# Scan factors made one chunk earlier, GpSimd's table products started later, six staging places for state outputs, conv's LayerNorm at nine chunks a tile

## Chip, cores and metric

One Trainium2 chip runs the same program on its 8 cores, each on its own slice of the batch (one prompt sequence and 16 sample sequences). The time is device microseconds of the slowest core. Engines are named as in the profile: PE is TensorE, DVE VectorE, ACT ScalarE, POOL GpSimd, SP SyncE.

## What is computed

One layer of a decoder with two parallel token mixers, an S5 state space model (SSM) and a conformer convolution, over 2192 tokens a core. Cut to what matters here:

```python
proj = x @ w_in + b_in                    # ssm_u | glu (two halves) | gate_a | gate_b
y, h_re, h_im = s5_scan(u, ...)           # h = abar * h + bbar @ u ; y = Re(c h) + d * u
z = gelu(y); pa = (z * sigmoid(z @ w_glu + b_glu)) @ w_a_out
cv = causal_depthwise_conv(hist, conv_w) + conv_b          # width 31
cv = silu(layer_norm(cv, conv_ln_g, conv_ln_b)); pb = cv @ w_b_out + b_b_out
mix = (gate_a * pa + gate_b * pb) @ w_o + b_o
x = layer_norm(ALPHA * x + mix); x = layer_norm(ALPHA * x + ff(x))
```

h_re and h_im after the last token are outputs too. The SSM is cut into blocks of 8 tokens: the factors abar to the powers 1 to 8 give tables (named WPE, then WTE, then winsc in HBM) that turn u into a block's contribution to the state, and the state is then carried over the blocks.

## The kernel before

The order of every engine's work is written out by hand; engines meet only at semaphores. Tokens are five tiles of 440 (the last 432). The stages come in this order, and tables give the place of side work by stage and chunk: G0, G1 (GLU projections of tiles 0 and 1, 8 chunks each, a chunk being two groups of 8 matmuls), U0 (16 chunks of ssm_u for tiles 0 and 1), G2 to G4, U1 (32 chunks), C (40 chunks of the convolution), GB, BO, GA (40 chunks each: gate_b, w_b_out, gate_a), SO (64 chunks, j = chunk // 8: the SSM's output), and then the dense stages WG, AO, WO and the feed-forward. Six PSUM banks turn in a fixed order, so PE needs the bank of six uses ago to be emptied.

- Set-up on DVE has five parts, placed by SET_UP: `pre_angle`, `pre_abar`, `pre_pow` (powers, in PW), `pre_bb` (BBR, BBI) and `pre_scan` (30 small operations: the factor tables ARP and AI2P of the scan). `pre_bb` releases POOL, which makes eight pairs of table products, e8 = 0 to 7, real and imaginary (three TENSOR_TENSORs each, L1110 to L1112, into TA or TAX by turns). ACT pads each pair into WPE (PRE_B_PAD, four ACTIVATEs), PE transposes it in two banks (PRE_B_PE, L1194), ACT and DVE copy the two banks to WTE, SP stores it.
- A product for e8 waits until the pad of e8 - 2 has read the buffer, and a pad for e8 until the transposes of e8 - 2 are done.
- Conv's LayerNorm (`conv_ln`, `conv_stats`) runs beside the chunks n = 0 to 79 of GB and BO. For a tile: squares on DVE (LN_SQ), sums by PE in two banks of their own (LN_ST), a square and a root on ACT (LN_ST, LN_SQRT), the reciprocal on DVE (`rstd`), two DVE operations for each of 8 channel groups (LN_NORM) and 8 SiLUs on ACT (LN_SILU). Tile t + 1's squares and sums share buffers with tile t's, so its chain follows behind. BO chunk 4t (n = 40 + 4t) needs all of tile t's SiLUs. In BO, DVE also empties each chunk's bank (L2139) ahead of that n's LayerNorm work. GB's banks are emptied by ACT (sigmoid).
- State outputs: after SO chunks 3, 7, ... 39, ten times. `state_out` on DVE copies a piece into LNA, PE transposes it (L1417), DVE copies it to the staging OST (L2071) and SP sends it out (L1008). Two places of OST turn, so the copy waits for the DMA of two before. PE's transpose waits for the LNA copy, which stands behind the former OST copy on DVE.
- In SO, PE reads XJ and HJ of block j from three slots; SP's load for j + 2 is sent when j - 1 is done (L881, L883). POOL's casts of the glu weights wait for chunk 31.

Of the kernel before, what the change touches and what calls it, by code (L numbers as in the profile page):

```python
# [149 lines left out]
NTI = 5  # L150
# [5 lines left out]
LAST = NTI - 1  # L156
# [42 lines left out]
ENTRY_TR = {("G0", 5): 5, ("G0", 6): 6, ("G0", 7): 7, ("G1", 4): 8, ("G1", 5): 9, ("G1", 6): 10, ("G1", 7): 11,  # L199
            ("G2", 3): 12, ("G2", 4): 13, ("G2", 5): 14, ("G3", 2): 15, ("G3", 3): 16, ("G3", 4): 17}  # L200

SET_UP = {("G0", 0): 0, ("G0", 3): 1, ("G0", 5): 2, ("G0", 7): 3, ("G1", 1): 4}
PRE_B_PAD = {("G1", 0): 0, ("G1", 2): 1, ("G1", 4): 2, ("G1", 6): 3, ("U0", 0): 4, ("U0", 4): 5, ("U0", 8): 6, ("U0", 12): 7}
PRE_B_PE = {("G1", 1): 0, ("G1", 3): 1, ("G1", 5): 2, ("G1", 7): 3, ("U0", 2): 4, ("U0", 6): 5, ("U0", 10): 6, ("U0", 14): 7}

U_TILES = [(0, 1), (2, 3, 4)]
U_PER = [2, 1]
# [33 lines left out]
RES_AFTER = [range(0, 3), range(3, 6), range(6, 10), range(10, 13), range(13, 17)]
# [95 lines left out]
def build():  # L337
# [37 lines left out]
    PE, ACT, DVE, POOL, SP = nc.tensor, nc.scalar, nc.vector, nc.gpsimd, nc.sync  # L375
# [16 lines left out]
    OST = K.sb("OST", [128, 2, 128], F32)  # L392
# [48 lines left out]
    BC2 = K.sb("BC2", [128, D], F32)  # L441
# [10 lines left out]
    SCR = K.sb("SCR", [128, 2, 256], F32)  # L452
# [72 lines left out]
    PS = PSUM_g.__enter__()  # L525
# [145 lines left out]
    def dma(name):  # L671
        return Dma(nc, name)
# [19 lines left out]
    AT = {}  # L692
# [70 lines left out]
    def sp_program():  # L763
# [206 lines left out]
        for k in range(40):  # L970
# [735 lines left out]
    def dve_program():  # L1706
# [350 lines left out]
        def state_out(i):  # L2057
            ri, g4 = divmod(i, 5)
            b = BANK["ss", 0, i]
            DVE.wait_ge(*G_SCAN.at(LAST, 1))  # L2060
            if g4 < 4:
                ncol = 128
                DVE.tensor_copy(out=LNA[:, 0:128].rearrange("p (s q) -> p s q", q=32),
                                in_=H0S[:, :, ri, 4 * g4:4 * g4 + 4].rearrange("p q s -> p s q")).then_inc(*D_SST.inc(0, i))
            else:
                ncol = 32
                DVE.tensor_copy(out=LNA[:, 0:32], in_=HCAR[:, :, ri]).then_inc(*D_SST.inc(0, i))
            DVE.wait_ge(*P_SS.at(0, i))
# [142 lines left out]
        for kind, i in WO_F1:  # L2211
# [18 lines left out]
            elif kind == "tr":  # L2230
                n = 128 * len(ROWS_OF[i])
# [150 lines left out]
```

## Time and profile before

| | us |
|---|---|
| median of 3 runs (range) | 1549.08 (1548.23 to 1552.72) |
| the profiled execution, its time | 1551.72 |
| its span, slowest core (all 8: 1523.8 to 1550.7) | 1550.7 |
| busy of core 7: PE, DVE, ACT, POOL | 1289.2, 891.6, 468.3, 396.1 |

The profile is of core 7. The time of an execution holds about 1 us around the span. "[x <-E t L]" behind a row is idle time of the row's engine just before it and who ended it.

### The profile page before, as it was taken

What the parts mean: (1) busy time and instruction counts of PE and PEld (TensorE: products, weight loads), DVE (VectorE), ACT (ScalarE), POOL (GpSimd) and SP (SyncE); (2) the same over time, 40 slices, a digit from 0 to 9 for tenths busy, and PEclk for the clock granted to TensorE, in tenths of its full rate; (3) what the DMA queues carried; (4) which work ended last, traced back from release to release, by engine and by line L of the source; (5) the groups of instructions that cost most, each with busy time, mean ns of one, the idle gap of its engine ahead of it and who ended that gap; (6) DMA issues with size and microseconds to landing.
All of it is one profiled execution on the core that took longest, in us unless ns stands there. A gap on an engine that the chain in (4) does not pass through costs nothing.

```text
span 1550.7 us, 30035 instructions; the slowest of 8 cores (1523.8 to 1550.7 us)
## 1 busy us (share of the span) xinstructions
PE 1289.2 (83%) x11094; PEld 708.7 (46%) x11094; DVE 891.6 (57%) x1646; ACT 468.3 (30%) x835; POOL 396.1 (26%) x607
## 2 busy tenths in 40 slices
PE   2747888777467977899669998898999999999994
PEld 2325744365344533455444554444445545544442
DVE  5676477627445778875105698876332342335776
ACT  2335433222123575146544100223103203202221
POOL 5356266554868820000000000000000000001333
PEclk8878899888778989999889999999999999999997
DMA  8746633268886311264692253002204103203112
GB/s 169 173 93 145 169 120 93 89 194 272 229 244 222 66 40 27 62 182 148 203 221 59 68 157 88 1 28 55 55 0 78 33 1 70 41 1 81 55 68 82
DMA packets 67196, 162.15 MB, mean 105 GB/s; under 512 B 15199, under 2 KB 40991, under 8 KB 58701
## 3 DMA queue, kind: packets, MB, share of 16 engines
q1 hardware_dynamic: 59277, 109.67, 23.4%
q0 software_dynamic: 5040, 36.93, 13.5%
q10 hardware_dynamic: 2736, 13.63, 2.7%
q8 instruction: 91, 1.49, 0.4%
q14 instruction: 52, 0.43, 0.1%
HBM read 159.86 MB, written 38.72 MB: 128 GB/s over the span
## 4 chain that ended last, share of the span: by engine, by line
PE 58%; DVE 16%; DMA 9%; issue 7%; SPq 4%; ACT 4%; POOL 1%; DVEq 1%; ACTq 0%; POOLq 0%
PE PS L1226 20%; PE PS L1244 16%; PE PS L1235 8%; PE PS L1425 4%; PE PS L1258 3%; DMA WSL<-winsc 2%; SPq L871 2%; PE PS L1308 2%; DMA W<-wall 1%; DMA X<-sgsc 1%; PE PS L1283 1%; DMA nre_s<-OST 1%; DMA nim_s<-OST 1%; DVE R L2220 1%; SPq L831 1%
## 5 line engine op out<-in xcount | busy, mean ns | idle before, releaser
L1244 PE MATMUL PS<-WSL,H 128*128 128x512 bf16 x1088 | 244.3, 382 | 9.5 <-DVE H L2178 9.5
L1039 POOL DMA_DIRECT2D WSL<-wall x26 | 14.6, 560 | 795.7 <-PE PS L1244 314.6
L1483 ACT ACTIVATE H<-PS,VECS 128x432 bf16<-128x432 f32 (+1 forms) x160 | 98.4, 623 | 315.1 <-PE PS L1226 315.1
L1235 PE MATMUL PS<-XB,WSL 128*128 128x440 bf16 (+1 forms) x800 | 164.6, 364 | 24.4 <-DMA W<-wall 8.4
L1244 PEld LDWEIGHTS PS<-WSL,H 128*128 128x128 bf16 x1088 | 106.7, 98 | 141.0 <-issue 15.3
L2252 DVE TENSOR_TENSOR R<-PS,R 128x512 f32<-128x512 f32 x136 | 93.9, 691 | 128.0 <-PE PS L1244 127.4
L2178 DVE TENSOR_TENSOR H<-H 128x432 bf16<-128x432 bf16 (+1 forms) x160 | 69.9, 446 | 131.2 <-ACT H L1483 130.8
L1226 PE MATMUL PS<-X,WSL 128*128 128x432 bf16 (+1 forms) x640 | 126.5, 361 | 5.6 <-DVE X L2234 5.6
L1235 PEld LDWEIGHTS PS<-XB,WSL 128*128 128x128 bf16 x800 | 78.7, 100 | 102.3 <-issue 38.1
L1226 PE MATMUL PS<-X,WS 128*128 128x432 bf16 (+1 forms) x640 | 119.6, 347 | 0.0
L1235 PE MATMUL PS<-XB,W 128*128 128x440 bf16 (+1 forms) x480 | 105.3, 375 | 5.7 <-DVE GL L1946 5.7
L1226 PEld LDWEIGHTS PS<-X,WSL 128*128 128x128 bf16 x640 | 64.3, 101 | 66.3 <-issue 14.8
L1308 PE MATMUL PS<-X,WSL 128*32 128x440 bf16 (+1 forms) x1280 | 73.7, 380 | 21.9 <-DMA X<-sgsc 19.6
L1226 PEld LDWEIGHTS PS<-X,WS 128*128 128x128 bf16 x640 | 62.6, 98 | 55.0
L1258 PE MATMUL PS<-XB,WSL 128*32 128x220 bf16 (+1 forms) x2048 | 73.8, 308 | 10.1 <-issue 9.8
L1226 PE MATMUL PS<-CVN,WSL 128*128 128x440 bf16 (+1 forms) x320 | 64.5, 363 | 14.9 <-ACT CVN L1483 13.2
L1235 PEld LDWEIGHTS PS<-XB,W 128*128 128x128 bf16 x480 | 49.3, 103 | 55.1 <-issue 20.2
L1258 PEld LDWEIGHTS PS<-XB,WSL 128*32 128x32 bf16 x2048 | 61.1, 106 | 19.9 <-issue 11.7
L1048 POOL TENSOR_TENSOR XH<-XH,SCR 128x160 f32<-128x160 f32 (+2 forms) x112 | 63.2, 564 | 16.3 <-POOL XH L1047 0.4
L1244 PE MATMUL PS<-WSL,MX 128*128 128x512 bf16 x272 | 64.3, 378 | 0.0
L1047 POOL TENSOR_TENSOR XH<-XH,SCR 128x160 f32<-128x160 f32 (+2 forms) x112 | 58.7, 524 | 16.1
L1425 PE MATMUL PS<-ZT,WSL 128*128 128x440 bf16 (+1 forms) x320 | 61.7, 353 | 0.7 <-ACT ZT L1482 0.7
(220 smaller groups left out, 2000.5 us busy)
## 6 DMA issues: line engine op xcount, KB each, us to landing
WSL<-wall POOLq DMA_DIRECT2D x26, 1024.0 KB, 8.8
WSL<-winsc ACTq DMA_DIRECT2D x11, 1024.0 KB, 8.5
X<-gsc SPq DMA_DIRECT2D x32, 303.0 KB, 6.7
XS<-xp SPq DMA_DIRECT2D x15, 512.0 KB, 10.7
R<-xp SPq DMA_DIRECT2D x15, 512.0 KB, 6.6
yp<-R SPq DMA_DIRECT2D x15, 512.0 KB, 2.6
X<-gsc SPq DMA_DIRECT2D x32, 220.0 KB, 6.9
WA<-winsc SPq DMA_DIRECT2D x5, 1024.0 KB, 5.9
```

The costliest lines, as they stand in the source:

```text
L871: SP.dma_start(out=xv[s:128:4, :, o:o + n], in_=src).then_inc(*x4_in[part][c % 2].inc())
L1047: step(POOL.tensor_tensor(out=x, in0=x, in1=m1, op=ALU.add))
L1048: step(POOL.tensor_tensor(out=x, in0=x, in1=m2[:, :, ::-1, :], op=ALU.add))
L1226: ins = MM(PS[:, b, 0:nt], lhsT=wm[:, kc, o4 * 128:(o4 + 1) * 128], rhs=rhs[:, kc, :], start=(kc == 0), stop=(kc == 7))
L1235: ins = MM(shifts(b, t), lhsT=wm[:, kc, o4 * 128:(o4 + 1) * 128], rhs=x[:, kc], start=(kc == 0), stop=(kc == 7))
L1244: ins = MM(PS[:, b, :], lhsT=cols(act, 128 * r, 128)[:, kc, :], rhs=wm[:, kc, :], start=(kc == 0 and bias is None), stop=(kc == 7))
L1258: ins = MM(PS[32 * s:32 * s + 32, b, qq * n:(qq + 1) * n], lhsT=wmat("in", q // 16)[:, kc, 32 * (q % 16):32 * (q % 16) + 32], rhs=view(XB, ...
L1308: ins = MM(PS[op, b, ns:nt], lhsT=lhsT, rhs=xv[:, jj, TOK0[t] + 4 * g:TOK0[t] + 4 * g + npr], start=(g == 0 and t < LAST), stop=(g == 7), ...
L1425: ins = MM(PS[:, b, 0:NT_OF[t]].rearrange("p (t k) -> p t k", t=TC), lhsT=wm[:, kc, 128 * (oc % 4):128 * (oc % 4) + 128], rhs=zt(t)[:, kc] ...
L1483: return ACT.activation(out=out, in_=in_, func=func, bias=bias, scale=scale)
L2178: TTm(out=h, in0=h, in1=h, op=ALU.mult).then_inc(*D_HD.inc(q, k))
L2252: TTm(out=half(r, h), in0=PS[:, BANK["f2", q, 2 * r + h], :], in1=half(r, h), op=ALU.add).then_inc(*D_F2.inc(q, 2 * r + h))
```

## The change

SET_UP puts `pre_scan` at G0 chunk 6, ahead of `pre_bb` (G0, 7), where it stood at G1 chunk 1 before. The pads and transposes of table e8 = 0 go from G1, 0 and 1 to G1, 2 and 3 and those behind follow closer, so that e8 = 7 ends at U0, 12 (14 before) and the pad is in four cases only one chunk ahead of its transpose. State outputs turn in six places: the two of OST and four in SCR (POOL's scratch of the scan, done by then), which lies where row table BC2 is loaded later, so that BC2's load waits for the last six DMAs. The LayerNorm tables have 9 chunks a tile in place of 11.

```diff
-SET_UP = {("G0", 0): 0, ("G0", 3): 1, ("G0", 5): 2, ("G0", 7): 3, ("G1", 1): 4}
-PRE_B_PAD = {("G1", 0): 0, ("G1", 2): 1, ("G1", 4): 2, ("G1", 6): 3, ("U0", 0): 4, ("U0", 4): 5, ("U0", 8): 6, ("U0", 12): 7}
-PRE_B_PE = {("G1", 1): 0, ("G1", 3): 1, ("G1", 5): 2, ("G1", 7): 3, ("U0", 2): 4, ("U0", 6): 5, ("U0", 10): 6, ("U0", 14): 7}
+SET_UP = {("G0", 0): 0, ("G0", 3): 1, ("G0", 5): 2, ("G0", 6): 4, ("G0", 7): 3}
+PRE_B_PAD = {("G1", 2): 0, ("G1", 4): 1, ("G1", 6): 2, ("U0", 0): 3, ("U0", 3): 4, ("U0", 6): 5, ("U0", 8): 6, ("U0", 11): 7}
+PRE_B_PE = {("G1", 3): 0, ("G1", 5): 1, ("G1", 7): 2, ("U0", 1): 3, ("U0", 4): 4, ("U0", 7): 5, ("U0", 9): 6, ("U0", 12): 7}
...
-LN_SQ |= {11 * t + 6 + i: (t + 1, range(4 * i, 4 * i + 4)) for t in range(4) for i in range(2)}
-LN_ST = {11 * t + 4: t for t in range(NTI)}
+LN_SQ |= {9 * t + 6 + i: (t + 1, range(4 * i, 4 * i + 4)) for t in range(4) for i in range(2)}
+LN_ST = {9 * t + 4: t for t in range(NTI)}
...
-LN_NORM |= {50: (LAST, (0, 1)), 51: (LAST, (2, 3)), 52: (LAST, (4, 5)), 53: (LAST, (6,)), 54: (LAST, (7,))}
-LN_SILU = {11 * t + 17: (t, range(8)) for t in range(4)}
+LN_NORM |= {42 + i: (LAST, cs) for i, cs in enumerate(((0, 1), (2, 3), (4, 5), (6,), (7,)))}
+LN_SILU = {9 * t + 15: (t, range(8)) for t in range(4)}
...
+    def ost(i):
+
+        i = i % 6
+        return OST[:, i] if i < 2 else SCR[:, (i - 2) // 2, 128 * (i % 2):128 * (i % 2) + 128]
...
-                row_load(BC2, 2, "ln1_g")
+                row_load(BC2, 2, "ln1_g", *(AT["ost", i] for i in range(4, 10)))
...
-            if i >= 2:
-                DVE.wait_ge(*AT["ost", i - 2])
-            DVE.tensor_copy(out=OST[0:ncol, i % 2, :], in_=PS[0:ncol, b, 0:128]).then_inc(*D_SS.inc(0, i))
+            if i >= 6:
+                DVE.wait_ge(*AT["ost", i - 6])
+            DVE.tensor_copy(out=ost(i)[0:ncol, :], in_=PS[0:ncol, b, 0:128]).then_inc(*D_SS.inc(0, i))
```

In the order of instructions the lines of the changed kernel stand five higher from L722 on (L1946 is now L1951). First place, DVE from chunk 6 of G0, before (GL<-PS is a chunk's GLU, XB the entry transposes' copy, L1859 the first of `pre_bb`):

```order
L1726 BN_AGGR MV<-ST 128x2
L1946 SCALAR_TENSOR_TENSOR GL<-PS,VECS,SG 128x440
L1753 TENSOR_SCALAR XB<-PS,VECS 128x4x32 x4
L1724 BN_STATS ST<-XS 128x6
L1725 BN_STATS ST<-XS 128x6
L1726 BN_AGGR MV<-ST 128x2
L1859 TENSOR_TENSOR TA<-BRE,SM 128x512
```

The same place now (the 30 operations of `pre_scan` begin with the first copy to ARP and end with the copy PS<-AI2P):

```order
L1731 BN_AGGR MV<-ST 128x2
L1838 COPY ARP<-PW 128x32
L1839 COPY AI2P<-PW 128x32
L1842 TENSOR_TENSOR PT<-ARP,PW 128x32
...
L1853 COPY PS<-ARP 128x64
L1853 COPY PS<-AI2P 128x64
L1951 SCALAR_TENSOR_TENSOR GL<-PS,VECS,SG 128x440
L1758 TENSOR_SCALAR XB<-PS,VECS 128x4x32 x4
L1729 BN_STATS ST<-XS 128x6
L1730 BN_STATS ST<-XS 128x6
L1731 BN_AGGR MV<-ST 128x2
L1864 TENSOR_TENSOR TA<-BRE,SM 128x512
```

The whole of `pre_scan` now stands ahead of the copies that G1 waits for and ahead of `pre_bb`. Second place, PE from the start of G1, before (L1194 are a table's transposes, L1179 the entry's):

```order
L1235 MATMUL PS<-XB,WSL 128x440 x8
L1235 MATMUL PS<-XB,W 128x440 x8
L1235 MATMUL PS<-XB,WSL 128x440 x8
L1235 MATMUL PS<-XB,W 128x440 x8
L1194 MATMUL PS<-IDB,WPE 128x128 x16
L1235 MATMUL PS<-XB,WSL 128x440 x8
L1235 MATMUL PS<-XB,W 128x440 x8
L1235 MATMUL PS<-XB,WSL 128x440 x8
L1235 MATMUL PS<-XB,W 128x440 x8
L1194 MATMUL PS<-IDB,WPE 128x128 x16
```

And now:

```order
L1240 MATMUL PS<-XB,WSL 128x440 x8
L1240 MATMUL PS<-XB,W 128x440 x8
L1240 MATMUL PS<-XB,WSL 128x440 x8
L1240 MATMUL PS<-XB,W 128x440 x8
L1240 MATMUL PS<-XB,WSL 128x440 x8
L1240 MATMUL PS<-XB,W 128x440 x8
L1240 MATMUL PS<-XB,WSL 128x440 x8
L1240 MATMUL PS<-XB,W 128x440 x8
L1199 MATMUL PS<-IDB,WPE 128x128 x16
L1240 MATMUL PS<-XB,W 128x440 x16
```

The first table's transposes went from behind chunk 1 to behind chunk 3, and the second's from behind chunk 3 to behind chunk 5. Third place, ACT in GB around the third tile's root, before (G<-PS are the sigmoids that empty GB's banks, LNA the square and the root, CVN<-LN the eight SiLUs):

```order
L1483 ACTIVATE G<-PS,VECS 128x432 x2
L1483 ACTIVATE G<-PS,VECS 128x440 x7
L1482 ACTIVATE LNA<-PS 128x440
L1483 ACTIVATE G<-PS,VECS 128x440
L1482 ACTIVATE LNA<-LNA 128x440
L1483 ACTIVATE G<-PS,VECS 128x440
L1483 ACTIVATE CVN<-LN,VECS 128x440 x8
```

And now:

```order
L1488 ACTIVATE G<-PS,VECS 128x432 x4
L1488 ACTIVATE G<-PS,VECS 128x440 x3
L1487 ACTIVATE LNA<-PS 128x440
L1488 ACTIVATE G<-PS,VECS 128x440
L1487 ACTIVATE LNA<-LNA 128x440
L1488 ACTIVATE G<-PS,VECS 128x440
L1488 ACTIVATE CVN<-LN,VECS 128x440 x8
```

Seven sigmoids stand between two tiles' SiLUs and the next square where nine stood; the rest of the row is the same.

## Rows read from the trace of the kernel before

**Rows 1.** Page, part 4: the chain that ended last, by engine.

```profile
PE 58%; DVE 16%; DMA 9%; issue 7%; SPq 4%; ACT 4%; POOL 1%; DVEq 1%; ACTq 0%; POOLq 0%
```

**Rows 2.** Waits of PE, whole span: us in total, times, longest.

```profile
PE PS L1226 <- ACT CVN L1483: 13.2, 2, 8.6
...
PE PS L1342 <- DVE OST L2071: 11.2, 1, 11.2
PE PS L1417 <- DVE LNA L2063: 11.0, 3, 6.0
...
PE PS L1235 <- ACT G L1483: 8.2, 2, 5.1
```

**Rows 3.** Timeline of PE, G1 and U0: start, duration, instructions, idle before.

```profile
86.59 3.09 PE L1235 MATMUL PS<-XB,WSL 128*128 128x440 bf16 x8 [1.73 <-DVE XB L1753]
...
101.21 1.87 PE L1194 MATMUL PS<-IDB,WPE 128*128 128x128 bf16 x16 [6.45 <-ACT WPE L1482]
...
122.33 1.01 PE L1194 MATMUL PS<-IDB,WPE 128*128 128x128 bf16 x8 [9.85 <-DVE WTE L1873]
...
144.50 3.57 PE L1258 MATMUL PS<-XB,WSL 128*32 128x220 bf16 x142 [0.34 <-DVE GL L1946]
...
191.19 1.65 PE L1235 MATMUL PS<-XB,WSL 128*128 128x440 bf16 x8
```

**Rows 4.** Timeline of DVE, G0 to G1.

```profile
75.36 0.19 DVE L1714 TENSOR_TENSOR PW<-PT 128x32 f32<-128x32 f32 x1
...
104.31 0.18 DVE L1833 COPY ARP<-PW 128x32 f32<-128x32 f32 x1
...
112.29 1.03 DVE L1839 TENSOR_TENSOR PT<-ARP,PW 128x32 f32<-128x32 f32 x1
...
121.50 0.69 DVE L1873 COPY WTE<-PS 128x1024 bf16<-128x1024 bf16 x1 [0.17 <-DVE PS L1848]
```

**Rows 5.** Timeline of POOL in G1: first products of e8 = 0 and e8 = 1.

```profile
92.45 1.05 POOL L1110 TENSOR_TENSOR TA<-BBR,PW 128x512 f32<-128x512 f32 x1 [16.76 <-DVE BBI L1864]
...
99.69 1.06 POOL L1110 TENSOR_TENSOR TAX<-BBR,PW 128x512 f32<-128x512 f32 x1
```

**Rows 6.** Timeline of ACT: the pads of one table, U0.

```profile
146.97 2.56 ACT L1482 ACTIVATE WPE<-TA 64x512 bf16<-64x512 f32 x4
```

**Rows 7.** Timeline of PE, GB and BO, at three of its four waits.

```profile
559.71 12.06 PE L1235 MATMUL PS<-XB,WSL 128*128 128x440 bf16 x64
574.86 6.26 PE L1235 MATMUL PS<-XB,WSL 128*128 128x440 bf16 x24 [3.10 <-ACT G L1483]
...
616.54 7.73 PE L1226 MATMUL PS<-CVN,WSL 128*128 128x440 bf16 x32 [8.62 <-ACT CVN L1483]
628.86 18.69 PE L1226 MATMUL PS<-CVN,WSL 128*128 128x432 bf16 x88 [4.59 <-ACT CVN L1483]
```

**Rows 8.** Timeline of DVE, GB: first use of the sums of tiles 2 and 3.

```profile
560.66 0.61 DVE L2025 SCALAR_TENSOR_TENSOR LNA<-PS,LNA 128x440 f32<-128x440 f32 x1 [4.35 <-ACT LNA L1482]
...
584.89 0.62 DVE L2025 SCALAR_TENSOR_TENSOR LNA<-PS,LNA 128x440 f32<-128x440 f32 x1 [6.79 <-ACT LNA L1482]
```

**Rows 9.** The chain in order of time, SO: start, duration, what.

```profile
758.64 10.16 DMA nre_s<-OST
...
774.88 16.26 DMA nim_s<-OST
```

**Rows 10.** Windows, SO: length, busy PE, PEld, DVE, ACT, POOL, clock, DMA share, GB/s.

```profile
738.60:805.80 67.20, 41.41 (x971) 31.71 (x971) 6.75 (x29) 30.35 (x74) 1.26 (x3) 0.80 0.80 223
...
738.50:748.50 10.00, 6.74 (x183) 4.68 (x186) 2.81 (x12) 8.18 (x18) 0.00 (x0) 0.88 0.52 185
...
781.00:786.00 5.00, 0.00 (x0) 0.00 (x0) 0.00 (x0) 0.02 (x1) 0.00 (x0) 0.77 1.02 158
```

**Rows 11.** DMA issues, 738.5 to 805 us: count, KB each, median us to landing.

```profile
HJ<-hbsc SPq DMA_DIRECT2D x5, 550.0 KB, 9.3
...
WSL<-wall POOLq DMA_DIRECT2D x2, 1024.0 KB, 17.2
```

More of the change, by code:

```diff
@@ L231 @@
 LN_SQ = {i: (0, (2 * i, 2 * i + 1)) for i in range(4)}
-LN_SQ |= {11 * t + 6 + i: (t + 1, range(4 * i, 4 * i + 4)) for t in range(4) for i in range(2)}
-LN_ST = {11 * t + 4: t for t in range(NTI)}
-LN_SQRT = {11 * t + 5: t for t in range(NTI)}
-LN_RQ = {5: 0} | {11 * t + 5: t for t in range(1, NTI)}
-LN_NORM = {11 * t + n: (t, cs) for t in range(4) for n, cs in ((8, (0, 1)), (9, (2,)), (10, (3, 4)), (11, (5,)), (15, (6,)), (16, (7,)))}
-LN_NORM |= {50: (LAST, (0, 1)), 51: (LAST, (2, 3)), 52: (LAST, (4, 5)), 53: (LAST, (6,)), 54: (LAST, (7,))}
-LN_SILU = {11 * t + 17: (t, range(8)) for t in range(4)}
+LN_SQ |= {9 * t + 6 + i: (t + 1, range(4 * i, 4 * i + 4)) for t in range(4) for i in range(2)}
+LN_ST = {9 * t + 4: t for t in range(NTI)}
+LN_SQRT = {9 * t + 5: t for t in range(NTI)}
+LN_RQ = {9 * t + 5: t for t in range(NTI)}
+LN_NORM = {9 * t + n: (t, cs) for t in range(4) for n, cs in ((8, (0, 1)), (9, (2,)), (10, (3, 4)), (11, (5,)), (13, (6,)), (14, (7,)))}
+LN_NORM |= {42 + i: (LAST, cs) for i, cs in enumerate(((0, 1), (2, 3), (4, 5), (6,), (7,)))}
+LN_SILU = {9 * t + 15: (t, range(8)) for t in range(4)}
 LN_SILU |= {n + 1: (LAST, cs) for n, (t, cs) in LN_NORM.items() if t == LAST}
@@ L662, in build @@
     D_SET, G_SET = sig("d_set", 5), sig("g_set", 4)
-    S_ID, S_ZR, S_FR, S_BB, S_AR = range(5)
+    S_ID, S_ZR, S_FR, S_AR, S_BB = range(5)
     S_ONES, S_ZERO, S_DT, S_MAG = range(4)
@@ L677, in build @@
     y_out = dma("y_out")
-    ost_out = [dma("ost_out0"), dma("ost_out1")]
+    ost_out = [dma(f"ost_out{i}") for i in range(6)]
     xh_in = [dma(f"xh_in{sl}") for sl in range(3)]
@@ L1007, in sp_program @@
                 dst = (nre_s, nim_s)[ri][128 * g4:128 * (g4 + 1), :] if g4 < 4 else (nre_p, nim_p)[ri]
-                SP.dma_start(out=dst, in_=OST[0:ncol, i % 2, :]).then_inc(*ost_out[i % 2].inc())
-                AT["ost", i] = ost_out[i % 2].last()
+                SP.dma_start(out=dst, in_=ost(i)[0:ncol, :]).then_inc(*ost_out[i % 6].inc())
+                AT["ost", i] = ost_out[i % 6].last()
             if k == 48:
```

## Prediction

> **What bounds the kernel now.** The chain of work that ended last is 58% PE, 16% DVE and 9% DMA [rows 1]. So the kernel is PE's row of work, plus the places where PE stands still, and I read PE's list of waits next, then the timelines around the waits that this change can touch. There are three such places, on all cores alike, so I work on core 7, the slowest.
>
> In G1 PE waits twice for the first tables: 6.45 us for the pads and 9.85 us for DVE's copy to WTE [rows 3]. The reader should see why the second is so long: DVE is in `pre_scan` from 104.31 until the copy at 121.50, 17.2 us for 30 small operations, and one that takes 0.19 us at 75.36 takes 1.03 us at 112.29 [rows 4]. At 75.36 POOL stands idle; from 92.45 on it makes products, one operation after the other [rows 5]. DVE and POOL get in each other's way.
>
> In GB and BO PE waits 8.2 us for sigmoids behind the SiLUs and 13.2 us for the SiLUs of the last two tiles [rows 2, 7].
>
> In SO PE waits 11.0 us for LNA copies and 11.2 us for a bank that a copy to OST holds [rows 2]; behind both stand output DMAs that landed up to 10.16 and 16.26 us after their issue, and they are the chain itself [rows 9].
>
> **G0 to U0: the factors and the tables.** Removed: `pre_scan` from G1, chunk 1. Added: the same 30 operations in G0, chunk 6, where POOL has nothing to do until `pre_bb` is through. At 0.2 us each [rows 4] that is 6 us in place of 17.2. They are not free: behind them on DVE stand the copies to XB for which PE starts G1 at 86.59 [rows 3], and `pre_bb`, for which POOL starts at 92.45 [rows 5]. So G1 starts at 92.6 and POOL at 98.4.
>
> From there PE runs four chunks. The first costs 5.0 us at the low clock level (a group of 8 takes 3.09 us there against 1.65 at the high one [rows 3]), the others 3.1, so PE asks for the first table at 107. POOL needs 99.69 - 92.45 = 7.24 us a table [rows 5]: the first is ready at 105.6, its last pads end at 108.4 with ACT's root of that chunk ahead of them. PE waits some 1.5 us and has the first transposes behind it at 109.5. Before it was past the second table's transposes, and so at the same chunk 4, at 123.3 [rows 3]. G1's other four chunks take the 21.2 us that they took from there to 144.50, less 2 us for the low clock after the 9.85 us wait, so U0 starts near 128.7, 15.8 us sooner.
>
> In U0 the pad now stands one chunk ahead of its transposes for e8 = 3, 5 and 6. A chunk lasts 1.6 us (64 matmuls at the pace of the 142 in 3.57 us [rows 3]), and ACT must empty a bank (0.8) and pad (2.56 [rows 6]): PE waits about 1.8, 1.8 and 0.8 us. U0 lasts 46.7 us [rows 3] with 26 us of its own matmuls, so there are gaps already that such waits can fall on, and I take 2 us of new loss. POOL's eighth table is ready at 98.4 + 8 x 7.24 = 156.3; PE asks for it at U0, 12, some 33 us into U0, near 162. POOL just keeps up. **Sum: 14 us** (G2 starts at 177 where it started at 191.19). Bounds: 18, if the gaps hide the new waits, and 7, if `pre_scan` and the pads lose 7 us more. What follows (scan steps, POOL's carry, stores, loads) is released by this work and moves with it.
>
> The Trainium skill (SBUF — State Buffer, "Who interferes with whom") says that a VectorE instruction with two SBUF inputs contends with a GpSimd instruction that reads SBUF and that one of them blocks for the other's whole length. The rows agree: 1.03 us is the length of one POOL product. By that rule `pre_scan` alone in G0 costs what its own 30 operations cost, and the sum is the same.
>
> **GB and BO: nine chunks a tile.** No instruction is added; PE has less to do between one tile's sums and the next. PE needs 12.06 us for 8 chunks [rows 7], 13.6 for nine, and 3 for the sums, 16.6 in all. DVE uses tile 2's sums at 560.66 and tile 3's at 584.89, 24.2 us later, and is idle for 6.79 of that [rows 8]: it has 17.4 us of work a tile. So DVE and not PE becomes the pace. ACT is no faster: PE runs 8 chunks from 559.71 and waits 3.10 until 574.86, since the sigmoid that it needs stands behind a root, eight SiLUs and four table loads [rows 7]; that 15.1 us stays, and behind it now come one chunk and the sums in place of three and the sums. I get 19 us a tile from tile 2 on. Tile 1 is held by DVE and POOL as before; tile 2's sums come 4 us sooner, tile 3's 10, the last tile's 12.5.
>
> Not all of this reaches PE. The last tile's 16 DVE operations stand behind BO's copies, about 3.1 us a chunk against PE's 1.5, and PE's banks come back at that pace for six chunks. Chunk 56, which starts at 628.86 after 4.59 us of waiting [rows 7], starts near 620.5. **Sum: 8 us**, against the 21.4 of the four waits. Bounds: 13 (the two SiLU waits of 13.2 gone and nothing for them) and 2 (ACT's blocking hits PE at each of four tiles and the clock with it).
>
> **SO: six places.** State output 6 waits for output 0, 9 for 3. Outputs 0 to 5 wait for none. Of the DMAs that held the chain, the one of 10.16 us is issued at 758.64; output 9's copy is due no sooner than 765, so the waits behind both DMAs of [rows 9] fall away. The 22.2 us of waits [rows 2] go from this place. What is late next is the loading: SO's DMA engines are busy at 0.80 over its 67.2 us, and at 1.02 while PE stands still [rows 10]. So 53.8 us of DMA work remain. The first 10 us run at 0.52, before anything changes, and 4.8 us of idle DMA stay there. That leaves 67.2 - 53.8 - 4.8 = 8.6 us to win if everything must land within SO. The row tables for the later gains need not; they were sent when output 9 was out and may now trail behind. I take **10 us**. Bounds: 3 and 22 (all waits gone, the loads keeping up). BC2's wait for six DMAs has the first 24 chunks of WG as cover.
>
> The Trainium skill (DMA: Bandwidth & Descriptors, "Issuing engines are not separate DMA queues") says that DMAs issued from any engine run on the same 16 DMA engines and interleave. This speaks against the change: POOL's glu casts wait for chunk 31, which now comes 12 us sooner, in the middle of the loads of blocks 5 to 7. The casts took 17.2 us to land among such loads, HJ 9.3 [rows 11]. By the rule the gain is the 8.6 us of the DMA share, not 22, and the total 1518.
>
> **Total.** 14 + 8 + 10 = 32 us. The profiled execution took 1551.7 us (span 1550.7), so 1519.7; it lay 2.6 us above the median of the runs, so **1517 us**. Less than 0.3% (4.6 us) either way is what a measurement of this kernel cannot tell from no change.
>
> **Rivals.**
> - *SO's waits only change their name* (17%). The casts and loads are as saturated at 1.02 [rows 10] as before and PE waits for XJ and HJ, or for instructions, as long as it waited for OST. SO gives 1 to 3 us: total 24, 1525. For it: the DMA share. Against it: the 20% in which the engines had nothing to do.
> - *The loads keep up* (12%): SO gives 20, total 42, 1507. For it: HJ landed 9.3 us after its issue in the median [rows 11], and each block is sent for two blocks ahead.
> - *The tables become the bound* (8%). POOL starts 6 us later and has 6 us of slack at its eighth table. If its products take 8.2 us a table, since ACT's pads hold the buffers, PE waits in U0 and the first place gives 7: 1524. For it: three pads one chunk ahead. Against it: 7.24 us a table while DVE ran beside it.
> - *Slower: the LayerNorm's pace takes PE's clock away* (3%). With ACT and DVE both full, PE would wait a little every few chunks of GB and BO and stay at the low level, where a group of 8 costs 1.44 us more (3.09 against 1.65 [rows 3]). GB and BO have 80 groups. The point from which it decides is 23 groups, 33 us, which eat the whole gain; 30 groups cost 43 us and give 1560. Against it: 12.06 us for the 8 groups behind tile 2's sums [rows 7], 1.51 each, shows the high level a few groups behind a wait.
> - *The change does nothing that counts* (2%), since the waits at the three places are others' slack: 1549. Against it: the output DMAs are on the chain itself.
>
> **Numbers.** My forecast has 58%, with a range of its own of 1510 to 1524 from the inner part of the bounds. Adding the bounds, the best is 18 + 13 + 22 = 53 (1496) and the worst 7 + 2 + 3 = 12 (1537); neither end is likely in all three places at once. The range of 1502 to 1532 takes in the first three rivals and leaves out the last two and the tails. Faster by over 0.3%: 95%; within 0.3%: 3%; slower: 2%.
>
> **What would show each step.** Right: `pre_scan` takes 5 to 7 us; PE's start of G1 comes 5 to 7 us later; the wait for WTE is gone and U0 starts 13 to 18 us sooner; PE has no wait for CVN; tile 3's sums are used 19 to 20 us after tile 2's; no DVE wait for an output DMA in SO; SO lasts 55 to 60 us with a DMA share of 0.9 or more. Wrong: long waits for WPE in U0; waits of PE for G at all four tiles; an SO of 65 us, in which PE waits for XJ, HJ or for issue; or one of 46.

## The result: faster by 0.67%, a third of what was predicted

The changed kernel takes 1540.14 us in the median of five executions (the kernel before: 1549.08). The ratio of the two is 0.9933, with a 95% interval of 0.9912 to 0.9955: 10 us less, between 7 and 14. One of the five executions was disturbed by a lower clock on one die and stands outside the ratio, and the profiled execution of kernel 2 below was disturbed on both dies, so its stages stand in brackets and no reading rests on them. Predicted were 1517 us and a range from 1502 to 1532.

The slowest core of the profiled execution (1536.16 us) is now core 3, with a span of 1535.1 us. Spans of single cores differ by 25 us within one execution, before and after, so I compare no single core but stages: each is the time from the start of its first matmul to that of the next stage, in the median over the eight cores, worked out from the two traces.

```
stage                                       before   after   difference
start to the first matmul of U0              144.3   129.7    -14.6
U0                                            46.3    53.2     +6.9
G2 to G4                                     106.4   106.7     +0.3
U1                                            68.2    67.0     -1.2
convolution                                  127.8   129.3     +1.5
GB, BO to the second table for SO            159.2   164.3     +5.1
from there to SO                              74.8    74.8      0.0
SO                                            67.2    60.8     -6.4
behind SO, to the end                        739.8   739.9     +0.1
sum                                                             -8.3
```

The tables for SO (`pre_c`, eight of them) are made in BO and GA; the second one's first matmul stands behind chunk 34 of BO. The expectations below call them the tables for GA.

So the first place gives 7.7 us, the second costs 5.1, the third gives 6.4. The 7.7 us are uncertain by some us: kernel 3 below does up to GB what the kernel before does, and is through U0 at 185.8 us, where the kernel before needs 190.6.

**G0 to U0.** These are PE's timeline rows on core 3 (start, duration, instructions, in brackets the idle time ahead of them and its releaser); [rows 3] answer to them.

```profile
93.87 3.09 PE L1240 MATMUL PS<-XB,WSL 128*128 128x440 bf16 x8 [8.31 <-DVE XB L1758]
...
111.15 1.05 PE L1199 MATMUL PS<-IDB,WPE 128*128 128x128 bf16 x16 [2.51 <-ACT WPE L1487]
...
130.81 3.20 PE L1263 MATMUL PS<-XB,WSL 128*32 128x220 bf16 x128 [0.34 <-DVE GL L1951]
136.08 1.10 PE L1199 MATMUL PS<-IDB,WPE 128*128 128x128 bf16 x16 [2.07 <-ACT WPE L1487]
...
144.53 1.41 PE L1263 MATMUL PS<-XB,WSL 128*32 128x220 bf16 x51 [2.28 <-issue]
...
153.65 1.56 PE L1199 MATMUL PS<-IDB,WPE 128*128 128x128 bf16 x16 [1.19 <-ACT WPE L1487]
...
161.51 1.05 PE L1199 MATMUL PS<-IDB,WPE 128*128 128x128 bf16 x16 [0.97 <-ACT WPE L1487]
...
177.91 4.83 PE L1263 MATMUL PS<-XB,WSL 128*32 128x220 bf16 x127 [5.85 <-issue]
185.99 0.28 PE L1263 MATMUL PS<-XB,WSL 128*32 128x220 bf16 x4 [3.24 <-issue]
```

G1 starts later, the first transposes wait 2.5 us, and U0 starts at 130.81 on this core. Then U0 is full of small waits: WPE three times, and five times (0.62 to 5.85 us) for nothing that the profile shows. Such waits were there before as well, on core 7 five of 9.8 us in all in U0 and U1 (up to 400 us), the longest 3.7 us:

```profile
PE PS L1258 <- issue: 9.8, 5, 3.7
```

Idle time is not all that U0 lost. Windows of U0 on core 3, before and now (stretch, length, busy time and count of PE, weight loads, DVE, ACT and POOL, granted clock, DMA share, GB/s):

```profile
141.80:188.88 47.08, 34.18 (x1153) 30.96 (x1154) 18.79 (x36) 22.09 (x41) 18.07 (x17) 0.94 0.62 169
130.81:186.33 55.52, 38.13 (x1168) 34.16 (x1169) 19.52 (x37) 25.37 (x46) 27.29 (x25) 0.88 0.67 168
```

PE is busy 4 us longer, for 16 transposes more and at a lower granted clock. DVE's rows show the first and the last of `pre_scan`'s operations, at 85.85 and 91.23, and POOL's row the start of the tables.

```profile
85.85 0.20 DVE L1838 COPY ARP<-PW 128x32 f32<-128x32 f32 x1
...
91.23 0.26 DVE L1853 COPY PS<-AI2P 128x64 f32<-128x64 f32 x1
```

```profile
99.74 1.05 POOL L1115 TENSOR_TENSOR TA<-BBR,PW 128x512 f32<-128x512 f32 x1 [27.81 <-DVE BBI L1869]
```

**GB and BO.** PE's list of waits on core 3, from 500 to 660 us (total, times, longest):

```profile
PE PS L1240 <- ACT G L1488: 10.4, 3, 6.9
PE PS L1231 <- DVE G L2144: 7.7, 6, 4.2
PE PS L1218 <- DVE G L2144: 4.0, 1, 4.0
PE PS L1231 <- ACT G L1488: 2.9, 1, 2.9
```

No wait for CVN is left, where [rows 2] had 13.2 us. In BO there are waits for DVE's copies to G instead, the longest two 4.2 and 4.0 us. DVE's timeline there:

```profile
622.47 0.91 DVE L1890 MEMSET KWE<- 128x1024 f32 x1 [0.16 <-issue]
...
625.12 2.39 DVE L2144 SCALAR_TENSOR_TENSOR G<-PS,VECS,G 128x432 bf16<-128x432 f32 x4
633.28 0.43 DVE L1723 TENSOR_SCALAR BBI<-BBI 128x512 f32<-128x512 f32 x1 [5.77 <-DMA BBI<-cim]
...
642.46 3.01 DVE L2144 SCALAR_TENSOR_TENSOR G<-PS,VECS,G 128x440 bf16<-128x440 f32 x5 [0.24 <-DVE CSE L1918]
```

DVE stands still for 5.77 us for the load of the imaginary part `cim`, on which the tables for SO rest (`pre_c_ready`, second part), and the copies that empty PE's banks queue behind it. The DMA issues of 620 to 634 us on core 3 (KB, us from issue to landing), and those of 630 to 650 us on core 7 of the kernel before:

```profile
WSL<-wall POOLq DMA_DIRECT2D x1, 1024.0 KB, 8.7
BBR<-cre SPq DMA_DIRECT2D x1, 256.0 KB, 7.0
BBI<-cim SPq DMA_DIRECT2D x1, 256.0 KB, 7.6
```

```profile
BBR<-cre SPq DMA_DIRECT2D x1, 256.0 KB, 2.6
BBI<-cim SPq DMA_DIRECT2D x1, 256.0 KB, 2.9
```

The same load takes 7.6 us in place of 2.9. GpSimd sends the 1 MB of GA's first weights as soon as PE is through chunk 19 of BO. Before, this came 2.4 us behind `cre`, on core 0 of that trace at 641.5 against 639.1; now it comes 1.6 us ahead of it, at 615.3 against 616.9. The order turned round on all eight cores.

**SO.** PE's waits on core 3 between 734 and 796 us, the DMA share of the stage, and its loads. Columns of the windows: stretch, length, busy time (count) of PE, weight loads, DVE, ACT and POOL, granted clock, DMA share, GB/s.

```profile
PE PS L1347 <- DMA HJ<-hbsc: 10.9, 3, 7.2
PE PS L1347 <- issue: 3.8, 1, 3.8
PE PS L1422 <- DVE LNA L2068: 2.4, 1, 2.4
```

```profile
734.10:744.10 10.00, 6.75 (x187) 4.75 (x190) 2.91 (x13) 8.19 (x18) 0.00 (x0) 0.85 0.56 187
744.10:795.10 51.00, 35.36 (x793) 26.61 (x786) 3.86 (x17) 22.08 (x56) 1.30 (x3) 0.76 0.97 257
734.10:795.10 61.00, 42.10 (x972) 31.36 (x972) 6.76 (x29) 30.27 (x74) 1.30 (x3) 0.78 0.90 246
```

```profile
XJ<-usc SPq DMA_DIRECT2D x5, 550.0 KB, 10.9
HJ<-hbsc SPq DMA_DIRECT2D x5, 550.0 KB, 12.6
```

OST and the output DMAs are gone from the list. HJ came in their place: it lands 12.6 us after its issue where it took 9.3 [rows 11]. Behind the first 10 us the DMA engines are busy at 0.97.

### The profile page after: what moved, and what is told of

It is laid out like the page before. It is cut to its first block, busy times and chain, and to the rows that moved or that the text cites. A ratio compares the mean times of both kernels' runs of the same rounds, so it can differ in the third digit from the quotient of the medians.

```text
span 1535.1 us, 30042 instructions; the slowest of 8 cores (1509.6 to 1535.1 us)
## 1 busy us (share of the span) xinstructions
PE 1286.7 (84%) x11094; PEld 703.3 (46%) x11094; DVE 880.6 (57%) x1646; ACT 469.3 (31%) x836; POOL 397.1 (26%) x607
## 4 chain that ended last, share of the span: by engine, by line
PE 62%; DVE 14%; DMA 9%; issue 7%; ACT 5%; SPq 3%; DVEq 0%; POOL 0%; ACTq 0%; POOLq 0%
PE PS L1231 20%; PE PS L1249 16%; PE PS L1240 9%; PE PS L1430 4%; PE PS L1263 4%; DMA WSL<-winsc 3%; PE PS L1313 3%; DMA HJ<-hbsc 2%; DMA W<-wall 1%; PE PS L1288 1%; DVE R L2225 1%; SPq L836 1%; ACT CVN L1488 1%; ACT L1488 1%; SPq L876 1%
## 5 line engine op out<-in xcount | busy, mean ns | idle before, releaser
L1249 PE MATMUL PS<-WSL,H 128*128 128x512 bf16 x1088 | 248.0, 386 | 7.9 <-DVE H L2183 7.9
L1044 POOL DMA_DIRECT2D WSL<-wall x26 | 14.6, 564 | 792.6 <-PE PS L1249 314.6
L1240 PE MATMUL PS<-XB,WSL 128*128 128x440 bf16 (+1 forms) x800 | 162.8, 360 | 35.5 <-ACT G L1488 10.6
L1240 PEld LDWEIGHTS PS<-XB,WSL 128*128 128x128 bf16 x800 | 77.6, 99 | 112.2 <-issue 46.7
L1240 PE MATMUL PS<-XB,W 128*128 128x440 bf16 (+1 forms) x480 | 100.0, 361 | 5.7 <-DVE GL L1951 5.7
L1263 PE MATMUL PS<-XB,WSL 128*32 128x220 bf16 (+1 forms) x2048 | 69.9, 295 | 14.6 <-issue 14.2
L1313 PE MATMUL PS<-X,WSL 128*32 128x440 bf16 (+1 forms) x1280 | 70.6, 365 | 13.3 <-DMA X<-sgsc 11.7
L1263 PEld LDWEIGHTS PS<-XB,WSL 128*32 128x32 bf16 x2048 | 58.0, 102 | 23.9 <-issue 17.4
```

Of the source, the lines that this page charges most:

```text
L1240: ins = MM(shifts(b, t), lhsT=wm[:, kc, o4 * 128:(o4 + 1) * 128], rhs=x[:, kc], start=(kc == 0), stop=(kc == 7))
L1249: ins = MM(PS[:, b, :], lhsT=cols(act, 128 * r, 128)[:, kc, :], rhs=wm[:, kc, :], start=(kc == 0 and bias is None), stop=(kc == 7))
L1263: ins = MM(PS[32 * s:32 * s + 32, b, qq * n:(qq + 1) * n], lhsT=wmat("in", q // 16)[:, kc, 32 * (q % 16):32 * (q % 16) + 32], rhs=view(XB, ...
L1313: ins = MM(PS[op, b, ns:nt], lhsT=lhsT, rhs=xv[:, jj, TOK0[t] + 4 * g:TOK0[t] + 4 * g + npr], start=(g == 0 and t < LAST), stop=(g == 7), ...
```

## Experiments

Each ratio is that of a kernel's executions to those of the kernel before on the same chip, with its 95% interval. Since cores differ so much, a second number stands beside it: the mean span of all eight cores, less that of the kernel before, with its 95% half-width, worked out from the same executions. A stage is measured as in the table above.

```
kernel                        ratio   interval          mean span    U0    GB..   SO
1  factors and tables alone   0.9937  0.9895 to 0.9979  -10.6 +-2.9  51.9  159.1  65.5
2  six places alone           0.9991  0.9949 to 1.0032   -5.7 +-2.6 (45.4  161.1  61.6)
3  nine chunks alone          1.0025  0.9987 to 1.0062   +3.6 +-2.4  44.0  164.8  66.6
4  whole, wall behind cim     0.9873  0.9821 to 0.9925  -21.8 +-1.3  53.9  159.2  60.9
5  4 with two places          0.9882  0.9832 to 0.9932  -15.7 +-3.3  52.0  159.3  67.6
6  4, memsets on GpSimd       0.9808  0.9751 to 0.9866  -24.8 +-3.2  50.4  152.3  61.3
7  4, pads two ahead          0.9897  0.9847 to 0.9947  -17.8 +-3.9  49.9  159.9  61.3
8  4, history later           0.9824  0.9771 to 0.9877  -26.8 +-3.3  47.9  158.8  61.8
9  whole again                0.9921  0.9893 to 0.9949  -13.9 +-2.3  51.1  164.9  61.0
10 4 again                    0.9884  0.9861 to 0.9907  -19.0 +-3.1  51.0  158.6  60.4
11 4, casts later             0.9887  0.9864 to 0.9910  -22.2 +-2.2  51.3  159.3  57.9
12 4 + 6 + 8                  0.9809  0.9784 to 0.9833  -28.7 +-2.7  47.1  152.6  61.1
13 12, LayerNorm at eleven    0.9858  0.9823 to 0.9893  -21.4 +-2.8  49.1  158.1  61.5
14 12, LayerNorm at ten       0.9830  0.9794 to 0.9865  -24.7 +-3.3  48.1  151.4  61.8
15 12 + 11                    0.9797  0.9759 to 0.9835  -28.8 +-2.8  46.7  152.7  59.1
16 12 again                   0.9846  0.9792 to 0.9900  -24.4 +-4.7  47.4  152.5  60.7
```

GB.. is the stretch from GB's first matmul to the second table for SO. Kernels 1 to 4 shared their runs of the kernel before, and so did 5 to 8, 9 to 12 and 13 to 16.

**1 to 3: each part by itself.** 1 has the edit of `SET_UP`, `PRE_B_PAD`, `PRE_B_PE` and the two names S_AR and S_BB, 2 that of `ost_out`, `ost` and the waits that go with them, 3 that of the `LN_` tables; all as in the change, on the kernel before.

> The kernel before with the change in G0 to U0 alone (factors in G0, tables a chunk later). Theory of what the two traces show: U0 starts 14 us sooner, and U0 gives 7 of it back, so 6 to 8 us faster than before, near 1542. The prediction's own term: 14 us faster, 1535. Rival: in the whole change this place gave nothing, since what the cores won here was lost again to transfers before the convolution: within 2 us of before.

> The kernel before with the six places for state outputs alone. Theory: SO is 6 us shorter in the median of the cores, as in the two traces (67.2 to 60.8), and the time falls by 5 to 7 us, near 1543. The prediction's term: 10 us. Rival: the waits only change their name, 1 to 3 us. In SO PE waits for HJ and no longer for OST or LNA behind an output DMA.

> The kernel before with conv's LayerNorm at nine chunks a tile alone. Theory: PE reaches chunk 24 of BO 8 us sooner and loses 9 us at the first two places where DVE prepares the tables for GA, so the time is within 3 us of before, perhaps slower by 1 to 5 (1550 to 1554). The prediction's term: 8 us faster, 1541. In the trace DVE waits 6 us for the load of the imaginary part, since the weight load of GpSimd is sent ahead of it.

U0 is 5.6 us longer with 1 and the stretch 5.6 us longer with 3, as in the whole change. For 2 the mean span says 6 us; its stage is read from kernel 5 below. By the mean spans the three make -12.7 us, the whole -13.9 (kernel 9), so they add up within their uncertainty. Of the ratios those of 2 and 3 can't be told from no change. The mean span gives kernel 1 10.6 us, more than the 7.7 of the two traces and less than the 14 predicted. The price of 3 shows in DVE's wait for `cim` on core 0 (total, times, longest):

```profile
DVE BBI L1718 <- DMA BBI<-cim: 6.8, 1, 6.8
```

**4 and 10: is it the load ahead of `cim`?** One wait more for GpSimd:

```diff
-        cast("s0", ("in", 6), P_BO.at(0, 19))
+        cast("s0", ("in", 6), P_BO.at(0, 19), AT["c"])
```

> The whole change, and GpSimd's load of GA's first weights in BO waits until the loads of the real and the imaginary part have landed. Theory (the 1 MB weight load takes the DMA engines from the 256 KB load): DVE's wait for it falls from 6.3 us to under 1, PE's two waits of 4.2 and 4.0 us to about 2 in all, and the time is 5 to 7 us below the whole change, near 1534. Rival (DVE's backlog and its 4.5 us of memsets are the loss, the load only lies beside them): 0 to 2 us, 1538 to 1540.

> The whole change as it stands, beside the three kernels after it, so that they can be compared with it on one chip. 0.993 of before, as at first.

> The whole change with the weight load behind the imaginary part, once more and now beside the whole change. Theory: 5 to 7 us below it (0.989), of which 4.7 in BO up to chunk 24 and 1.4 behind it. The first time it read 0.987. Rival: that the whole change read 0.993 and this 0.987 came from two chips and not from the kernels; then they are within 2 us here.

The stretch falls from 164.3 and 164.9 us (whole, twice) to 159.2 and 158.6 (twice), 5.1 and 6.3 us. In the runs side by side the ratio falls from 0.9921 to 0.9884, 5.7 us (the intervals just overlap), and the mean span by 5.1. DVE's wait and the load on core 2 of the first:

```profile
620.06 0.43 DVE L1723 TENSOR_SCALAR BBI<-BBI 128x512 f32<-128x512 f32 x1 [1.12 <-DMA BBI<-cim]
```

```profile
WSL<-wall POOLq DMA_DIRECT2D x1, 1024.0 KB, 9.4
...
BBR<-cre SPq DMA_DIRECT2D x1, 256.0 KB, 2.7
BBI<-cim SPq DMA_DIRECT2D x1, 256.0 KB, 3.0
```

The order of the loads is the cause of this part. The rival, that DVE's backlog is the whole loss, falls. But on all cores PE still waits 5 us ahead of the first table, so the backlog is a part.

**5: the six places, on that kernel.** `ost_out`, `ost` and the waits as before.

> The whole change with the weight load behind the imaginary part (the experiment before), but with two places for state outputs as before. Theory (the six places are worth the 6 us by which SO is shorter in every trace that has them): SO takes 66 to 67 us and not 61, and the time lies 5 to 7 us above the same kernel with six, near 0.991 to 0.992 of before. Rival (the six places are worth 1 to 2 us in the time, as the run with them alone read, since the stages behind SO give it back): within 2 us of it, 0.988.

SO takes 67.6 us and not 60.9 or 60.4 (kernels 4 and 10). By the mean span the places are worth 3 to 6 us (-15.7 against -21.8 and -19.0, on other chips). The ratios, 0.9882 against 0.9873 and 0.9884, can't tell. That the slowest core gains as much as the stage is not shown.

**6: the rest of BO's loss.** GpSimd clears the four buffers, behind its first load in GB:

```diff
+        for h in range(2):
+            POOL.wait_ge(*AT["hb", LAST, h])
+        for buf, n in ((BBP, 2048), (CP0, 2048), (CSE, 4096), (KWE, 2048)):
+            ins = POOL.memset(view(buf, 0, [(1, n)]).bitcast(F32), 0.0)
+        ins.then_inc(*G_SET.inc(0, S_CLR))
...
-                for buf, n in ((BBP, 2048), (CP0, 2048), (CSE, 4096), (KWE, 2048)):
-                    ins = DVE.memset(view(buf, 0, [(1, n)]).bitcast(F32), 0.0)
-                dv(ins)
+                DVE.wait_ge(*G_SET.at(0, S_CLR))
```

> As the kernel with the weight load behind the imaginary part, and the four memsets ahead of the tables for GA are made by GpSimd in GB and not by DVE in BO. Theory (what is left of BO's loss is DVE's backlog, of which the memsets are 5.3 us): PE's wait ahead of the first of these tables falls from 5 us to near 0 and the time by 4 to 5 us, 0.984 of before. Rival (the load of the imaginary part is late by itself, since it is sent when the buffer is free and takes 3 to 8 us): PE waits as long, 0.987. A second rival: the memsets collide with DVE's LayerNorm in GB and BO comes no sooner, 0.987 to 0.990.

The stretch falls by 6.9 us to 152.3, more than the 5.3 us that the memsets last. `cre` and `cim` are also sent some 6 us sooner behind GB's start, and DVE has no idle time for them on core 0. Both rivals fall.

**7 and 8: what U0 gives back.** 7 moves pads and transposes, 8 moves GpSimd's load of the history from behind the last pad to behind its first scan (`scan_carry(0, 0)`), some 50 us later.

```diff
-PRE_B_PAD = {..., ("U0", 0): 3, ("U0", 3): 4, ("U0", 6): 5, ("U0", 8): 6, ("U0", 11): 7}
-PRE_B_PE = {..., ("U0", 1): 3, ("U0", 4): 4, ("U0", 7): 5, ("U0", 9): 6, ("U0", 12): 7}
+PRE_B_PAD = {..., ("U0", 0): 3, ("U0", 2): 4, ("U0", 5): 5, ("U0", 8): 6, ("U0", 11): 7}
+PRE_B_PE = {..., ("U0", 2): 3, ("U0", 4): 4, ("U0", 7): 5, ("U0", 10): 6, ("U0", 13): 7}
```

> As the kernel with the weight load behind the imaginary part, and in U0 each pad stands two or three chunks ahead of its transposes again (transposes at 2, 4, 7, 10 and 13). Theory (of the 7 us that U0 gives back 4 are these waits): PE's waits for WPE in U0 fall from 6 us to under 2, U0 takes 46 us and not 49.8, and the time falls by 3 to 4 us, 0.985. Rival (they cost nothing, since PE would stand still for instructions or for the weights of the state input anyway): U0 is shorter, the stages behind it longer, 0.987.

> As the kernel with the weight load behind the imaginary part, and GpSimd's 1.2 MB load of the history stands behind its first scan of G2 and not in U0. Theory (U0's idle time for nothing that the profile shows, 4 to 6 us at chunk 14 and 2 to 3 at chunk 15, is a fetch of instructions behind this load's packets): these two gaps fall to 1 to 2 us each, U0 takes 46 us, and the time falls by 3 to 4 us, 0.985. Rival (the gaps have another cause): they stay, 0.987. If G2 to G4 get as much longer as U0 gets shorter, the load's price has only moved.

I measured the step from the start of one of U0's own matmuls to that of the next at fixed places, in the mean over the cores; where transposes stand between the two, they count in it with 1.0 to 1.3 us. Where PE waited for WPE it was 3.6, 2.4 and 2.1 us in the whole change; with 7 it is 0.1, 1.3 and 0.1, and the transposes of the first and the last place have moved elsewhere. But a step of 1.9 us grew to 4.3, and one of 0.1 to 3.9 with such transposes in it now, at places where PE waits for nothing that the profile shows; U0 got 1 to 4 us shorter, and the time (0.9897) is not below that of kernel 4. So most of the wait for WPE lay on other idle time, and its removal showed that. With 8 the step that was 3.9 us in the whole change and 4.1 in kernel 4 (the 5.85 us row above) is 0.95; the last one, 3.2 and 2.2, stays at 2.6. On core 3 of kernel 8:

```profile
164.25 3.23 PE L1265 MATMUL PS<-XB,WSL 128*32 128x220 bf16 x127 [0.37 <-issue]
170.50 0.38 PE L1265 MATMUL PS<-XB,WSL 128*32 128x220 bf16 x4 [3.01 <-issue]
```

U0 takes 47.9 us, 3 to 6 less, at a granted clock of 0.93 in the mean of the cores (0.87 in kernel 4, 0.90 in kernel 10), and G2 to U1 don't get longer (106.3 and 65.0 against 105.7 and 65.9), so the price didn't move. The wait of 5.85 us is tied to the history load, of which these rows of 160 to 182 us on core 3 of the whole change speak:

```profile
GLUS<-sconv_fm POOLq DMA_DIRECT2D x1, 1248.0 KB, 15.3
...
WB<-winsc SPq DMA_DIRECT2D x1, 1024.0 KB, 16.1
```

What PE lacks there is probably its instructions. If one counts PE's matmuls, weight loads and semaphore instructions from one of these idle times to the next, those above 0.5 us on core 3 of the whole change stand 512, 769, 255, 256, 3328, 768, 1025, 1279 and 5633 apart: multiples of 256 within one. That speaks for code that arrives in blocks of 256. That a block is late because of the load's packets is not shown: a queue of instructions is in the trace, but nothing links a wait to one of its packets.

**11: SO's casts.** GpSimd's two loads for the stage behind SO, later:

```diff
-        cast("s2", ("glu", 0), P_SO.at(0, 31))
-        cast("s1", ("glu", 1), P_SO.at(0, 31))
+        cast("s2", ("glu", 0), P_SO.at(0, 39))
+        cast("s1", ("glu", 1), P_SO.at(0, 47))
```

> As the one before, and GpSimd's two weight loads for the stage behind SO are sent behind chunks 39 and 47 of SO and not behind chunk 31. Theory (by the rule on one set of DMA engines: the waits for HJ, 11 us, are the loads of HJ behind these 2 MB): the waits for HJ fall to 6 or less, SO takes 57 and not 61 us, 3 us may come back as a wait for the weights of the next stage, and the time falls by 1 to 4 us. Rival (the whole of SO's loads is the bound, whatever their order): SO plus the wait behind it stays at 61 to 62, no difference.

SO gets 2.5 us shorter, and WG, which uses these weights, takes 61.6 us in both, so nothing comes back there. From SO to the end it is 741.1 us, 739.5 in kernel 10; single cores lie between 738 and 745 in both, so this tells nothing. On core 4 of kernel 10, and then of this one:

```profile
PE PS L1347 <- DMA HJ<-hbsc: 12.7, 3, 5.6
```

```profile
PE PS L1347 <- DMA HJ<-hbsc: 8.5, 2, 4.9
```

The waits for HJ shrink and don't vanish. The ratio did not move (0.9884 and 0.9887); the mean span fell by 3.2 us, within its uncertainty. The order of the loads is a part, their sum the larger one.

**12 to 16: the mends together, and the number of chunks.** 12 and 16 are one kernel, with the edits of 4, 6 and 8. 13 sets the `LN_` tables back to eleven chunks a tile, 14 to ten, 15 adds the edit of 11.

> The whole change with three things mended: the weight load behind the imaginary part, the memsets on GpSimd, the history load behind GpSimd's first scan. If the three act on waits of their own, the gains over the whole change add up: 6 + 5 + 5 = 16 us, 0.983 of before or less. If the loads only shift each other, it reads like the best of the three alone, 0.981 to 0.983 by their runs, and the stages behind U0 get back what U0 wins.

> As the kernel with three things mended, but conv's LayerNorm at eleven chunks a tile as before. From GB's start to the chunk behind the second table in BO the kernel before takes 160 us, the whole change 165, the one with three mended 153.5. Theory (nine chunks a tile are worth what the prediction said, once nothing stands behind them): this stretch takes 160 us here and the time is 5 to 7 us above nine chunks, 0.985. Rival (the gain of the mended kernel is the memsets' alone, and nine chunks are worth nothing): 154 us, 0.981. Third: they are worth a part, 156 to 158, 0.983.

> As the kernel with three things mended, at ten chunks a tile. PE's waits for sigmoids in GB and BO, 9 us at its last two chunks and 3.2, 3.2, 1.8 and 1.7 us behind, say that ACT is late at nine chunks. Theory: ten take away most of the waits of GB and give the stretch 1 to 3 us, 0.980. Rival: the wait for the SiLUs comes back as at eleven, the stretch is as long as at nine or longer, 0.981 to 0.984.

> As the kernel with three things mended, with the two weight loads behind chunks 39 and 47 of SO. SO was 2.5 us shorter with them in the run with one thing mended, and the time the same. Theory: SO takes 58 us and not 61 and nothing comes back behind it, so 2 to 3 us, 0.979. Rival: no difference in the time, 0.981.

> The kernel with three things mended once more, for the three beside it: 0.981.

12 is 0.9809 beside the whole change's 0.9921 in the same runs: 17 us, about what the stages say of the three one by one (5 to 6, 7 and 3 to 6), so they add up. In the stretch nine chunks take 152.6 and 152.5 us, eleven 158.1, ten 151.4: with nothing behind them nine are worth 5.6 us and ten one more. The ratios of 13, 14 and 16 overlap (the kernel of 16 read 0.9809 and 0.9846), so by the time alone nine, ten and eleven are not told apart; the stage tells them apart, since in it the cores agree. 15 is the fastest that I ran, 0.9797, a median of 1513.12 us. Its lead over 16 is 4.4 us by the mean span, with half-widths of 2.8 and 4.7: likely, not shown.

## Why the prediction was wrong

The signs of the first and the third term were right, the places too. Two terms were too large, and one, GB and BO, had the wrong sign: 8 us of gain that came as 5.1 us of loss.

**G0 to U0, 14 predicted, 7.7 measured.** Up to U0 the working held. `pre_scan` takes 5.6 us (6 predicted), each operation 0.2, POOL idle beside it. G1 starts 5.4 us later in the median of the cores, PE waits 2.5 us for the first table (1.5) and has its transposes behind it at 112.2 on core 3 (109.5, for core 7), and U0 starts 14.6 us sooner (15.8). The Trainium skill (SBUF — State Buffer, "Who interferes with whom") says that a VectorE instruction with two SBUF inputs contends with a GpSimd instruction that reads SBUF. The 17.2 us that became 5.6 once POOL was idle agree. The waits for WPE in U0 came as worked out too: 2.07, 1.19 and 0.97 us on core 3, predicted 1.8, 1.8 and 0.8. (The pads of all five tables in U0 stand one chunk ahead of their transposes, not of three; PE waits for these three alone.)

The step that failed is "I take 2 us of new loss" in U0: it was 6.9. The idle time is the smaller part. In the mean of the cores U0 grew by 6.7 us, and PE stands still for 14.2 of it where it did for 11.3: 2.9 us, so the gaps did take in a part of the waits. Another 1.0 us is the transposes of the fourth table, which stood in G1 before. The remaining 2.8 us are the same matmuls at a lower granted clock, 0.88 against 0.95 in the mean; the sum reckoned with the clock in G1 (2 us) and not in U0. Within the idle time one gap grew, from 2.2 to 3.9 us in the mean: it stands near chunk 14, behind the history load, which is sent some 37 us into U0 before and after. Experiment 8 shows what this load costs in the new U0, 3 to 6 us with the clock; I had written that what follows moves with the work, and left it out of the sum. What the load cost before is not shown. POOL was not the bound: 7.5 us a table, the last one ready at 160.1 (156.3 predicted), and PE does not wait for it.

**GB and BO, 8 predicted, 5.1 slower measured.** Tile 3's sums are used 21.0 us behind tile 2's and the last tile's 20.8 behind these (19 predicted), and the last ones 8.3 us sooner after GB's start (12.5): 104.4 us before, 96.1 now. The terms of the 19 make 19.6 (15.1, one chunk of 1.5 and the sums of 3), and on core 3 they came as 14.9, 2.7 and 3.4: the chunk behind the wait runs at a granted clock of 0.54. The wait that I kept at 3.1 us is there at three tiles (2.80 and 2.88 us beside one of 6.86), close to what I had listed as a sign of being wrong, such waits at all four. Still the LayerNorm itself gives 5.6 us (13 against 12 and 16), near the 8. The step that failed is its end: I followed the gain to chunk 56 and stopped. Behind it DVE has `pre_c_ready`. Before, PE stood still for CVN at that point and DVE was close behind it, so nearly all of the memsets and of the load was covered: eleven chunks take 158.1 us with the memsets moved and 159.2 with them on DVE. At nine chunks PE runs on until its banks are full, 5.8 us of the memsets show (6.9 against 1.1), and PE passes chunk 19 before `cre` is sent, so the 1 MB load goes first and costs 5.1 us. -5.6 + 5.8 + 5.1 = +5.3, the 5.1 that the traces show. The Trainium skill (DMA: Bandwidth & Descriptors, "Issuing engines are not separate DMA queues") says that DMAs issued from any engine run on the same 16 DMA engines and interleave. The 7.6 us of `cim` beside GpSimd's load and 3.0 without it agree. I weighed this rule for SO and not for BO.

**SO, 10 predicted, 6.4 measured.** The mechanism was right: outputs wait for none, DVE has no wait for an output DMA, and the loads are the bound. The step that failed is the size: the working gave 8.6 by the DMA share, and I took 10. The share of 0.90 over 61.0 us is 54.9 us of DMA work (53.8 predicted), and the first 10 us leave 4.4 us idle (4.8). The term was mis-sized in the rest: 51 us at 0.97 are not 51 at 1, and the row tables did not trail behind but were sent within SO, as were all state outputs. The first rival, waits that change name, was half right: HJ took the place of OST and LNA, for 11 of 22 us.

The sum of the terms as measured, 7.7 - 5.1 + 6.4 = 9.0 us, is near the 10 us of the result. No rival had this end: I had let all three gains stand or fall by their own place, and none by what comes next.

## What to carry to other kernels

Where a stall goes, list everything that the stalled and the releasing engine do next and whose cover the stall was, DMAs that other engines send at a chunk's number above all: the order of two loads can turn round without an edit to either. Measure a change on many cores by stages and not by the slowest core, whose choice alone moves by more than the change. A small edit whose gain does not come may need its neighbour mended before it is judged: nine chunks read slower alone (+3.6 us by the mean span), gave nothing in their stretch once the loads were in order (159.2 us, as before), and were worth 5.6 us once the memsets were out of the way too.

## What the hardware showed beyond that

Two loads of 256 KB, sent 0.4 us apart, land 2.6 to 3.0 us after their issue on the eight cores of the kernel before, and 6.8 to 8.2 us after it in the changed one, where a 1 MB load was sent 1.6 us ahead of the first. Four memsets of 128 x 5120 f32 in all take DVE 4.5 us of its own time, and moved to GpSimd in GB they cost nothing that a stage shows (GB and BO to the second table: 152.3 us against 159.2). Idle times of PE for nothing that the profile shows lie whole multiples of 256 of its instructions apart, within one, and the one near chunk 14 of U0 fell from 3.9 to 0.95 us in the mean when a load of 1.2 MB was moved away. Spans of the eight cores of one execution of the same program differ by 25 us; by the first matmul of U0 they already differ by 8 before and 5 after.
